# A hybrid encoder: retention's result in a buffer of its own, one turn of the memory probabilities placed between two exponentials, and the updates of a blockwise inverse made for half the columns

**Trace summary.** How to read it: one execution, slowest core, us unless ns; L and a number is a source line. 1 busy time by engine, 2 the same in 40 slices (tenths; PEclk the granted TensorE clock), 3 DMA queues, 4 the chain that set the end, 5 groups by cost and what they waited for, 6 DMA issues and landing times.

```text
span 1551.1 us, 22543 instructions
## 1 busy us (share of the span) xinstructions
PE 1292.0 (83%) x9904; PEld 829.3 (53%) x9904; DVE 340.0 (22%) x800; ACT 224.2 (14%) x465; POOL 111.0 (7%) x83
## 2 busy tenths in 40 slices
PE   8999999999669696787689999999976757757767
PEld 7477888884326352343247668889632413314324
DVE  2264630121010110101113377410211101001012
ACT  2312211211000010000011042321111001100012
POOL 1400201000200000000002013400000000000000
PEclk9999999999789898899889999999999979979978
DMA  9633038547999999999998330295599999999995
GB/s 365 246 109 110 4 128 352 212 177 325 420 421 421 416 417 421 417 422 421 421 400 314 108 110 3 97 392 209 217 421 421 421 421 422 421 422 422 422 422 203
DMA packets 90054, 484.49 MB, mean 312 GB/s; under 512 B 4464, under 2 KB 4976, under 8 KB 40944
## 3 DMA queue, kind: packets, MB, share of 16 engines
q1 hardware_dynamic: 89968, 483.21, 76.9%
HBM read 482.15 MB, written 1.05 MB: 312 GB/s over the span
## 4 chain that ended last, share of the span: by engine, by line
PE 49%; issue 31%; DMA 16%; DVE 2%; SPq 1%; ACT 1%; PEldq 1%; PEld 0%; POOL 0%; POOLq 0%; DVEq 0%; ACTq 0%
PE bank L405 13%; DMA ring<-in_w_up 12%; PE bank L414 5%; PE bank L693 4%; DMA ring<-in_w_down 4%; PE bank L965 3%; PE bank L488 2%; PE bank L443 2%; PE bank L937 2%; PE bank L939 2%; PE bank L455 2%; PE bank L914 2%; PE bank L1004 2%; PE bank L834 1%; PE bank L511 1%
## 5 line engine op out<-in xcount | busy, mean ns | idle before, releaser
L965 PE MATMUL bank<-ring,const 128*32 128x512 f32 x1920 | 291.4, 765 | 199.2 <-DMA ring<-in_w_up 137.6
L965 PEld LDWEIGHTS bank<-ring,const 128*32 128x32 f32 x1920 | 78.4, 136 | 392.7 <-issue 392.7
L405 PE MATMUL bank<-front,ring 128*128 128x256 f32 x704 | 155.2, 380 | 0.0
L405 PEld LDWEIGHTS bank<-front,ring 128*128 128x128 f32 x704 | 133.4, 190 | 18.3 <-issue 1.0
L1458 DVE TENSOR_TENSOR small<-small,bank 128x512 f32<-128x512 f32 x16 | 11.0, 688 | 477.6 <-PE bank L965 477.6
L1463 DVE TENSOR_TENSOR xT<-xT,bank 128x512 f32<-128x512 f32 x64 | 44.0, 688 | 235.8 <-PE bank L1018 235.8
L414 PE MATMUL bank<-ring,front 128*128 128x512 f32 x192 | 83.8, 595 | 0.0
L996 PE MATMUL bank<-xT,const 128*128 128x256 f32 x320 | 73.4, 385 | 0.0
L914 PEld LDWEIGHTS bank<-const,xn 128*128 128x128 f32 x576 | 66.0, 192 | 10.9 <-issue 10.8
L996 PEld LDWEIGHTS bank<-xT,const 128*128 128x128 f32 x320 | 59.6, 190 | 20.7 <-issue 13.4
L1004 PE MATMUL bank<-ring,const 128*32 128x512 f32 x512 | 58.3, 595 | 12.5 <-ACT dsm L1745 12.5
(11 more groups left out here) (353 smaller groups left out, 1490.9 us busy)
## 6 DMA issues: line engine op xcount, KB each, us to landing
ring<-in_w_up SPq DMA_DIRECT2D x64, 2048.0 KB, 28.7
ring<-in_w_down SPq DMA_DIRECT2D x60, 2048.0 KB, 27.3
ring<-in_w_gate SPq DMA_DIRECT2D x56, 2048.0 KB, 29.2
ring<-in_w_in SPq DMA_DIRECT2D x10, 2048.0 KB, 15.6
ring<-in_w_out SPq DMA_DIRECT2D x4, 2048.0 KB, 7.8
ring<-in_mem_w_q SPq DMA_DIRECT2D x4, 2048.0 KB, 8.0
ring<-in_mem_w_o SPq DMA_DIRECT2D x4, 2048.0 KB, 23.5
ring<-in_w_down SPq DMA_DIRECT2D x8, 1024.0 KB, 22.5
```

What stands on the lines that cost most here:

```text
L405: mm = pe.matmul(b[:, q * T:(q + 1) * T], w[:, ch, (f + q) * P:(f + q + 1) * P], rhsT[:, ch, :], start=ch == 0, stop=ch == DC - 1)
L965: mm = pe.matmul(bank[3 + part][e * SLOTS:(e + 1) * SLOTS, :], xg[:, ch, e * SLOTS:(e + 1) * SLOTS], w[e // 2][:, e % 2, q * DE:(q + 1) * ...
```

**Old kernel.**

- time, median of 3: 1550.42 us (1547.95 to 1552.05)
- the profiled execution's own time: 1552.91 us
- span of its profile: 1551.1 us
- mean granted TensorE clock: 0.923
- PE (TensorE matmul) busy: 1292.0 us, 83%
- DVE (VectorE) busy: 340.0 us, 22%
- ACT (ScalarE) busy: 224.2 us, 14%
- POOL (GpSimd) busy: 111.0 us, 7%
- DMA: 484.49 MB, mean 312 GB/s

**Reference program.**

```python
def retention_mixer(q, k, v, gate, norm_g):
...
    o = jnp.swapaxes(o_f + o_b, 1, 2)
    mu = jnp.mean(o, axis=-1, keepdims=True)
    var = jnp.mean(jnp.square(o - mu), axis=-1, keepdims=True)
    o = ((o - mu) * lax.rsqrt(var + EPS)).reshape(b, s, h * dh) * norm_g.astype(F32)
    o = o * jax.nn.silu(gate.astype(F32))

def gated_delta_direction(q, k, v, g, beta):      # chunks of 64 tokens
...
    lmat = jnp.where(strict, jnp.einsum('bhnid,bhnjd->bhnij', k_beta, k) * decay, 0.0)
    rhs = jnp.concatenate([v * beta[..., None], k_beta * jnp.exp(gc)[..., None]], axis=-1)
    sol = lax.linalg.triangular_solve(lmat + jnp.eye(c, dtype=F32), rhs, left_side=True, lower=True)

def memory_cross_attention(hq, m, w_q, w_k, w_v, w_o):
...
    scores = jnp.einsum('bshe,bmhe->bhsm', q, k).astype(F32) * (MEM_HEAD_DIM ** -0.5)
    p = jax.nn.softmax(scores, axis=-1).astype(v.dtype)
    o = jnp.einsum('bhsm,bmhe->bshe', p, v).reshape(b, s, D_MODEL)
    return o @ w_o
```

**Patch.** Retention's result and its scratch move to front[:, 1024:2048], and VectorE's wait for yB ahead of the inverse goes. The updates of the inverse go through a new function: each matmul takes 32 of the 64 columns of its moving operand, read with a stride (every second block of 2^n columns), and VectorE subtracts 256 instead of 512 elements per partition, written with that stride. The products low x inv stay at 64 columns. In the memory attention the turn of head 0 stands ahead of the scores of heads 2 and 3 on TensorE; on ScalarE its copy stands behind the exponential of head 0, and that of head 1 behind that of head 2.

```diff
--- before.py
+++ after.py
@@ -274,8 +274,8 @@
         rot2 = m4[:, 1024:2048].rearrange("p (t k) -> p t k", t=TT)
         bqkT = m3[:, 0:1024].rearrange("p (c t) -> p c t", c=4)
         retS = xn[:, :, :].rearrange("p t (u k) -> p (t u) k", k=512)
-        ret_o = m4[:, 0:512]
-        ret_s = m4[:, 512:1024]
+        ret_o = front[:, 1024:1536]
+        ret_s = front[:, 1536:2048]
         diffT = m3[:, 1024:1536].rearrange("p (f t) -> p f t", f=2)
 
         units = lambda m: m.rearrange("p (u k) -> p u k", k=CHUNK)
@@ -347,6 +347,13 @@
         OUT_OF, MQ_OF, MO_OF, UNITS_OF = (10, 6), (12, 8), (14, 10), (16, 12)
         MIX_PARTS = [((0, 1), 0), ((0, 1), 1)] + [((2, 3), i) for i in range(4)] + [((4, 5), i) for i in range(3)] + [((0, 1), 2), ((4, 5), 3), ((0, 1), 3)]
         halves_of = (slice(0, CHUNK), slice(CHUNK, P))
+
+        def half_columns(ap, n, odd):
+
+            if len(ap.shape) == 2:
+                return ap.rearrange("p (g two b) -> p g two b", two=2, b=1 << n)[:, :, odd, :]
+            return ap.rearrange("p u (g two b) -> p u g two b", two=2, b=1 << n)[:, :, :, odd, :]
+
         last_reader_of, done_of, filled_of, gdn_read_of = ([{} for l in range(DEPTH)] for k in range(4))
         xTf, xnTf = (m[:, :, :].rearrange("p c t -> p (c t)") for m in (xT, xnT))
         by_chunk = lambda m: m.rearrange("p (c t) -> p c t", c=DC)
@@ -693,6 +700,16 @@
                             mm = pe.matmul(b[h, k * CHUNK:(k + 1) * CHUNK], lhsT[h, u, :], eye[h, :] if rhs is None else rhs[h, u, :], start=True, stop=True)
                     end(r, mm, name)
 
+                def chunk_updates(d, lhsT, rhs, n, odd, name):
+
+                    b = fill("v")
+                    for k in range(8):
+                        u = 8 * d + k
+                        for h in halves_of:
+                            mm = pe.matmul(b[h, k * 32:(k + 1) * 32].rearrange("p (g b) -> p g b", b=1 << n), lhsT[h, u, :],
+                                           half_columns(rhs[h, u, :], n, odd), start=True, stop=True)
+                    end("v", mm, name)
+
                 for d in range(2):
                     pe.wait_ge(mix.inv0_ready, d + 1)
                     chunk_products("a", d, invT, None, f"inv{d}")
@@ -708,8 +725,8 @@
                         if n > 1:
                             need(f"invT{d}")
                         if n < LEVELS - 1:
-                            chunk_products("v", d, invT, prod, f"inv{d}")
-                        chunk_products("v", d, prod, invT, f"invT{d}")
+                            chunk_updates(d, invT, prod, n, d, f"inv{d}")
+                        chunk_updates(d, prod, invT, n, 1 - d, f"invT{d}")
 
                 pe.wait_ge(mix.scaled, 4)
                 for d in range(2):
@@ -822,6 +839,7 @@
                     if n == 0:
                         pe.wait_ge(mix.summed, 2 + own_memory)
                         sums_by_token(by_chunk(xnf), "v")
+                turn_probs(1, (0,))
                 for h in (2, 3):
                     memory_scores(h)
 
@@ -835,7 +853,7 @@
                                            start=kc == 0, stop=kc == 1)
                     end("a", mm, f"attT{h}")
 
-                turn_probs(1, (0, 1))
+                turn_probs(1, (1,))
                 weighted_values(0)
                 turn_probs(1, (2,))
                 weighted_values(1)
@@ -1242,7 +1260,6 @@
                 for d in range(2):
                     b = take()
                     taken(v.tensor_tensor(lT[:, 8 * d:8 * d + 8, :], b[:, :].rearrange("p (u k) -> p u k", u=8), lT[:, 8 * d:8 * d + 8, :], ALU.mult))
-                v.wait_ge(*filled["yB"])
                 for d in range(2):
                     o = invT[:, 8 * d:8 * d + 8, :]
                     own(v.tensor_tensor(o, lT[:, 8 * d:8 * d + 8, :], again(level[:, 0, d, :], 8), ALU.mult))
@@ -1270,8 +1287,13 @@
                             if n == 1 and m is inv:
                                 v.wait_ge(*done[f"inv0{d}"])
                             b = take()
-                            o = m[:, 8 * d:8 * d + 8, :]
-                            taken(v.tensor_tensor(o, o, b[:, :].rearrange("p (u k) -> p u k", u=8), ALU.subtract))
+                            if n < LEVELS - 1:
+                                o = half_columns(m[:, 8 * d:8 * d + 8, :], n, d if m is inv else 1 - d)
+                                taken(v.tensor_tensor(o, o, b[:, 0:256].rearrange("p (u g b) -> p u g b", u=8, b=1 << n), ALU.subtract))
+                            else:
+                                at = 32 * (1 - d)
+                                o = m[:, 8 * d:8 * d + 8, at:at + 32]
+                                taken(v.tensor_tensor(o, o, b[:, 0:256].rearrange("p (u b) -> p u b", u=8), ALU.subtract))
 
                     if n == 1:
                         v.wait_ge(mix.gexp, 3)
@@ -1677,6 +1699,10 @@
                 for h in range(3):
                     b = take()
                     taken(s.mul(memQ[:, 2 * h:2 * h + 2, :], b[:, :].rearrange("p (c t) -> p c t", c=2), 256 ** -0.5))
+                def turned_probs(h):
+                    b = take()
+                    taken(s.copy(probT[:, h].rearrange("p c q -> p (c q)"), b[:, :]))
+
                 for h in range(NH):
                     s.wait_ge(mix.maxed, NH + h + 1)
                     b = bank[(done["mem_scores"][1] - NH + h) % 4]
@@ -1688,17 +1714,13 @@
                     if h == 0:
                         b = take()
                         taken(s.mul(memQ[:, 6:8, :], b[:, :].rearrange("p (c t) -> p c t", c=2), 256 ** -0.5))
-
-                def turned_probs(h):
-                    b = take()
-                    taken(s.copy(probT[:, h].rearrange("p c q -> p (c q)"), b[:, :]))
+                    if h in (0, 2):
+                        turned_probs(h // 2)
 
                 def attended(h):
                     b = take()
                     taken(s.copy(attT[:, 2 * h:2 * h + 2, :], b[:, :].rearrange("p (c t) -> p c t", c=2)))
 
-                turned_probs(0)
-                turned_probs(1)
                 attended(0)
                 turned_probs(2)
                 attended(1)
```

**Effect.** Faster: a run takes 1.0% less time than it did.

| | before | after |
|---|---|---|
| time, median of 4 | 1551.24 us (1547.95 to 1552.59) | 1536.31 us (1535.28 to 1536.97) |
| the profiled execution's own time | 1552.91 us | 1536.40 us |
| span of its profile | 1551.1 us | 1534.6 us |
| mean granted TensorE clock | 0.923 | 0.932 |
| DVE busy | 340.0 us | 322.8 us |

The ratio is 0.9899, with a 95% interval of 0.988 to 0.9919: 14.9 us less by the medians.

What follows compares the result with a forecast made beforehand. The prediction took TensorE to set the time in the mixer and memory attention, with short waits for VectorE and ScalarE. Its terms, 2 + 7.5 + 3.6 = 13 us, gave 1537.5 us, range 1528 to 1545.

Steps and rivals of the forecast that it cites:

- the term for the updates: Inverse's levels: VectorE's saving counts 12 times 0.25 us, 6 to 10 products 0.15 us each; 7.5 us in both layers.
- the early turn: Memory attention: turning head 0 early ends TensorE's 2.03 us wait for a copy; about 1.8 us per layer, 3.6 in both.
- half the columns shorten an update from 0.95 to 0.8 us: Inverse's level products on TensorE: 18 of 28 per layer are updates, each expected to fall from 0.95 to about 0.8 us.
- the weight load: Inverse's updates on TensorE: it stays, so half the columns shorten an update only to about 0.8 us.
- The wait for yB: Ahead of the inverse: without it TensorE can begin right behind yB; about 2 us in layer 0, 0 in layer 1.
- an earlier TensorE reaches the end: Expert stages behind the change: their buffers are full when TensorE arrives, so an earlier start should reach the end.
- The rival, that strided reads make an update longer: Inverse's updates: about 0.5 us longer each, adding 18 us over 36 against 5.6 kept; near 1563 us; slower 0.06.

**Why the prediction was right in its sum and wrong in two of its terms.**

The change made the kernel 14.9 us faster (1551.24 to 1536.31 us, ratio 0.9899, interval 0.988 to 0.9919); the prediction said 13 us, 1537.5 us. In the two profiles the term for the updates came out 2.7 us smaller and the one for the memory attention 3.8 us larger than it said. That the sum fits so well is in part luck: the two errors have opposite signs.

**The main cause.** About half of the gain, 7.4 us in the two profiles, comes from the memory attention. In each layer TensorE had waited 2.03 us for a copy of head 0's turned probabilities that ScalarE made only behind all four exponentials. With the order alone changed the kernel took 1542.41 us against 1550.49 us, and the stretch from the last query product to the output projection fell from 17.82 to 14.12 us in both layers. The rest of what the profiles show is the inverse: 4.8 us in its level products, where VectorE's scaling is no longer held up by GpSimd's masks (3.85 to 1.71 us) and so no longer makes TensorE stop, and 2.4 us before them, from its earlier start in layer 0.

**The step that was too small: the early turn, predicted at 1.8 us per layer.** It gave 3.7 us. 2.0 us is the wait, close to the prediction. The other 1.7 us is the granted clock: behind the wait the kernel before ran at 0.56 of full speed, mostly the lower level of 1.2 GHz, and eight records of head 0's weighted values took 3.45 us; they take 1.73 us in the chain of the kernel after, at 2.4 GHz. The row with 3.45 us had been read for the 2.03 us in front of it only. This part isn't a fixed price. With the wait in place and TensorE idle in it, the stretch took 17.8 us in 3 of 8 cases (both layers of the kernel before, layer 1 with retention's home alone) and 16.1 us in 5 (both layers with the masks later, both with the updates alone, layer 0 with the home alone). Four unneeded matmuls in the wait gave 16.1 us in both layers, which so proves little. Shown is that no stretch without the wait had the loss (six of them: after the change, with the order alone, and with only the subtraction halved), and that the same wait sometimes brings it, in one execution in one layer and not in the other; what decides stayed open. The transfers that ran beside don't tell the cases apart: the busy share of the DMA engines was 1.03 in one with the lowered clock and 1.02 in one without. In the mean over those 8 the order is worth about 2.65 us per layer (2.02 us, and three eighths of 1.7 us); with that the terms as measured would sum to 12.3 us.

**The step that failed: half the columns shorten an update from 0.95 to 0.8 us.** They don't. Four updates of 32 columns took 3.71 us, 0.93 us each, and the updates of 64 columns had followed each other 0.93 us apart too; the 0.95 us was the mean of a piece of 11 products, three of them full ones. With the 64-column updates put back on TensorE and only the subtraction halved, the kernel took 1536.29 us, and the 30 products from yB's end 28.16 instead of 28.13 us. The Trainium skill, page "TensorE: Matmul & The Clock Gate", section "Back-to-back issue gap", puts matmuls of 1 to 64 columns at the same 60 or so cycles, about 25 ns; by that rule no gain is to be had below 64 columns, and the trace agrees in that, with 29 ns for a record at either width (a matmul here leaves two records). Counted by records, the 25 ns aren't a floor of issue here: the q and k products of the same kernel, of the same 64 x 64 shape but on all four quadrants of the array instead of two, start 64 records within 0.94 us, 15 ns each. Their line in the chain of waits of the kernel before, layer 0:

```profile
135.86 1.09 PE bank L650 x64
```

For each quadrant that is one record in 59 ns, and in the updates, on two quadrants, it is one in 58 ns. So a quadrant's own pace, not the issue, seems to bind in both; whether that pace is the weight load, as the prediction said, no run separates.

**The updates' term was right in its place and wrong in its reason: 7.5 us predicted, 4.8 us measured, 4.1 us with the updates alone.** The prediction took the 3.85 us of VectorE's scaling as given and counted the time that VectorE saves in the subtractions behind it (12 times 0.25 us, and 6 to 10 products at 0.15 us, which is 3.9 to 4.5 us per layer and not the 3.5 to 4 us it said). But the 3.85 us themselves went: the scaling took that long beside GpSimd's masks and 1.71 us when they didn't hold it, since single operations of 0.28 us waited for a whole mask of 1.3 us. In the line of the scaling over the whole kernel, before and then after (shortest, median and longest in ns), that is the last number:

```profile
L1264 DVE TENSOR_TENSOR ring<-front,dsm x48: 276/284/1385, 161.7 to 956.9; 128x128 f32<-128x128 f32 x48
```

```profile
L1281 DVE TENSOR_TENSOR ring<-front,dsm x48: 282/284/293, 159.3 to 945.9; 128x128 f32<-128x128 f32 x48
```

Two masks held up each of the first two scalings of a layer, by 2.1 to 2.2 us each time; the next subtractions came late, and TensorE stopped at three places. One more wait in the kernel before, which lets GpSimd mask only behind the scaling and leaves all updates and subtractions full, took the scaling to 1.70 us, the level products from 28.68 to 26.64 us, where the updates alone took them to 26.61 us, and the kernel from 1550.49 to 1545.14 us. (Its profiled execution was 9.3 us shorter than that of the kernel before, 3.4 us of it from the clock behind the memory attention's two waits and not from the masks.) So a shorter subtraction isn't needed for this gain; it is one way to let VectorE begin its scaling earlier against the mask. The lines of the kernel before in which they meet, layer 0:

```profile
161.74 3.85 DVE L1264 TENSOR_TENSOR ring<-front,dsm 128x128 f32<-128x128 f32 x8
162.65 2.59 POOL L1849 TENSOR_TENSOR xn<-work,const 128x512 f32<-128x512 f32 x2 [1.98 <-PE bank L693]
```

There the mask comes 0.91 us after the scaling begins; after the change it comes 1.20 us after, takes 1.63 us itself, and VectorE isn't held. The page "SBUF — State Buffer" of the Trainium skill, section "Who interferes with whom", says that a VectorE instruction with two SBUF inputs contends with a GpSimd instruction that reads SBUF, that the ports they share are an exclusive lock, with the order of issue deciding who blocks, and that a VectorE instruction with at most one SBUF input, outside the 2-port modes, doesn't contend. The trace agrees: the scaling has two, and the subtraction, with one input in PSUM, keeps 0.69 us beside a mask. Why the last two operations of a scaling after the change, 0.02 us and more behind the recorded start of a mask, aren't held, and the sixth in the kernel before, 0.11 us behind it, is, stays open.

**The wait for yB was right.** 2 us were predicted in layer 0 and 0 in layer 1; from yB's end to the first level product it is 1.84 instead of 4.24 us in layer 0, and in layer 1, where VectorE is late anyway, 0.19 us more. Layer 1's 3.11 us before and 3.30 us after hold a lowered clock as well (0.57 granted before, 0.50 to 0.57 after); with the masks put later, at a granted clock of 1.00, it was 2.68 us. Retention's home alone took 1548.06 us against 1550.47 us.

**That an earlier TensorE reaches the end was right.** The expert stage of layer 0 gave nothing back: TensorE entered it 7.95 us earlier, and was 8.2 us ahead at layer 1's decay gates behind it. The stage varies by itself, though: 584.8 us in the profile before, 584.5 us after, and 584.8 to 587.1 us in the six others. So a gain of 2 us at the end is shown by the medians and not by a single profile.

**The rival, that strided reads make an update longer, fell:** 0.93 us with runs of 2 to 32 columns alike. The three parts alone have the ratios 0.995, 0.9962 and 0.9975, product 0.9887, beside 0.9899 for all: they add up within the intervals. By the medians they sum to 16.7 us against 14.9 us; in the profiles the clock behind the memory attention's wait is part of the gain of more than one of them.

**What to carry to other kernels.**

Before halving the work of small matmuls, find out whether their columns set the pace; here 64 x 64 blocks took the same 0.93 us for 16 of them with 64 or 32 columns. Where an operation's mean is far above its median, look at what runs beside it on the other engines: a wait that orders GpSimd's SBUF work behind VectorE's two-input operations gave the level products as much here (28.68 to 26.64 us) as the half-column updates did (26.61 us). And read the rows behind a short idle time of TensorE too, as the clock granted there can cost as much as the idle time, in some executions and not in others.

**What the runs showed of the hardware that was not expected.**

- VectorE with both inputs in SBUF beside GpSimd's mask: single operations up to 1385 ns instead of 284 ns. In the other order the mask took 1.63 instead of 1.26 us.
- The same 2.0 us of idle TensorE was followed by a granted clock of 0.56 in one kernel and of 1.00 in another, with 3.45 and 1.99 us for the same eight records; in one execution, of the kernel with retention's home alone, it was 1.00 in layer 0 and 0.65 in layer 1.
- A moving operand read in runs of 2 to 32 fp32 columns cost TensorE nothing, and 32 columns saved nothing against 64: 29 ns a record in both. Two quadrants or four made no difference to the pace of one: 58 and 59 ns a record.
- VectorE's subtraction with strided output took 0.42 us for 256 elements per partition at every stride, and the same 0.42 us when its PSUM input was read with the stride too.
